# A hybrid decoder step: the lower half of the first v chunk made by GpSimd in both mixing layers

### What does this kernel compute?

```python
h = rmsnorm(x, g_norm)
p = h @ w_in                                  # columns: u 384, v 384, xb 384, q 256
a_out, v_rows = mixer_a(u, v, g_v, w_s, b_s, chunk_len)   # u * (W_s v + b), inside chunks
b_out = mixer_b(ext, n_prefix, pos0, w_pool, s_pool)      # trailing mean pooling
x_out = mixer_x(q, mk, mv)                    # cross-attention of q into memory keys and values
merged = jnp.concatenate([rmsnorm(a_out, ...), rmsnorm(b_out, ...), rmsnorm(x_out, ...)], axis=-1)
x = x + merged @ w_out
```

### Which lines change?

In each of the two layers the subtraction for chunk `c0 + 5`, the first chunk of v, moves from VectorE's program to GpSimd's, ahead of its masking of the layer's tables. GpSimd waits until the chunk's upper half is there and counts `pool_lo`. VectorE makes the maxima of the prompt scores directly after the lower half of `c0 + 4`, then waits for `pool_lo` and raises `lo_ready` for GpSimd's chunk, so that the count stays in order.

```diff
@@ semaphores
+            "pool_lo",
@@ GpSimd, in the loop over the layers
                     pool.dma_start(table[:, :], io["table"][1]).then_inc(table_in[1], 16)
                     pool.dma_start(state[:, :], io["state"][1]).then_inc(state_in[1], 16)
 
+                c = C_LAYER[l] + 5
+                pool.wait_ge(hi_ready, c + 1)
+                nc.gpsimd.tensor_tensor(wlo[:, c % SPL, :], raw[:, c % RAWS, :], whi[:, c % SPL, :].bitcast(F), ALU.subtract)\
+                    .then_inc(S["pool_lo"], 1)
                 pool.wait_ge(table_in[l], 16)
@@ VectorE, in the loop over the layers
                 pack(l)
-                lo_static(dve, c0 + 4, c0 + 5)
+                lo_static(dve, c0 + 4)
                 for n, i in enumerate((2, 3, 0, 1)):
                     dve.wait_ge(S["sc_done"], 4 * l + n + 1)
                     link(V.reduce_max(mx[:, 2 * i:2 * i + 2], bank[4 + i][:, :].rearrange("p (g m) -> p g m", g=2), AX.X))
                     V.tensor_scalar(nmx[:, 2 * i:2 * i + 2], mx[:, 2 * i:2 * i + 2], -1.0, None, ALU.mult)\
                         .then_inc(S["max_out"], 1)
+                dve.wait_ge(S["pool_lo"], l + 1)
+                dve.sem_inc(lo_ready, 1)
                 lo_static(dve, c0 + 6)
```

More of the change, by code:

```diff
@@ L275, in build @@
             "y_hi_out", "y_out", "y_last_out", "scat_done", "x_added", "fin_out",
-            "to_row_out", "from_row_out", "got_added", "zero_set", "hx_packed", "pair_in", "pair_out", "left_hi", "left_lo", "xn_blank", "xg_out", "xm_blank", "xm_turned", "ticked", "settled")}
+            "to_row_out", "from_row_out", "got_added", "zero_set", "pool_lo", "hx_packed", "pair_in", "pair_out", "left_hi", "left_lo", "xn_blank", "xg_out", "xm_blank", "xm_turned", "ticked", "settled")}
         zero_filled, x_spread, rows_in, y_saved = (sem(n) for n in ("zero_filled", "x_spread", "rows_in", "y_saved"))
```

### What did one profiled run look like?

How to read it: one execution, slowest core, us unless ns; L and a number is a source line. 1 busy time by engine, 2 the same in 40 slices (tenths; PEclk the granted TensorE clock), 3 DMA queues, 4 the chain that set the end, 5 groups by cost and what they waited for, 6 DMA issues and landing times.

```text
span 1463.9 us, 21521 instructions
## 1 busy us (share of the span) xinstructions
PE 1438.0 (98%) x7614; PEld 1224.8 (84%) x7614; DVE 1173.5 (80%) x1115; ACT 953.1 (65%) x921; POOL 114.9 (8%) x129
## 2 busy tenths in 40 slices
PE   7999999999999999999999999999999999999997
PEld 6899999999999788888888888888888887888785
DVE  6667766655565888988988888898898889889997
ACT  7546343344455777777777777777777777777774
POOL 1223111002222100000000000000000000002100
PEclk9999999999999999999999999999999999999999
DMA  9643677655423999999999999999999999999992
GB/s 359 256 149 145 236 280 259 226 193 177 179 104 116 383 364 362 373 385 365 344 412 364 357 394 367 360 375 369 372 347 399 362 361 394 358 363 358 405 397 105
DMA packets 67425, 456.31 MB, mean 312 GB/s; under 512 B 7652, under 2 KB 7946, under 8 KB 15911
## 3 DMA queue, kind: packets, MB, share of 16 engines
q1 hardware_dynamic: 59687, 427.91, 77.3%
q0 software_dynamic: 5680, 20.49, 3.7%
q10 hardware_dynamic: 2016, 7.34, 1.3%
HBM read 434.10 MB, written 21.88 MB: 311 GB/s over the span
## 4 chain that ended last, share of the span: by engine, by line
PE 93%; DVE 3%; ACT 1%; DMA 1%; issue 1%; DVEq 0%; POOL 0%; SPq 0%; ACTq 0%
PE bank L326 29%; PE bank L327 29%; PE bank L328 29%; PE bank L1893 2%; DVE wlo L314 1%; DMA raw<-in_stream 1%; ACT whi L310 1%; PE bank L1653 0%; PE bank L1522 0%; PE bank L1521 0%; ACT xn L635 0%; PE bank L1871 0%; PE bank L1825 0%; PE bank L1714 0%; PE bank L1864 0%
## 5 line engine op out<-in xcount | busy, mean ns | idle before, releaser
L314 DVE TENSOR_TENSOR wlo<-raw,whi 128x2048 fp32r<-128x2048 f32 x400 | 915.8, 2292 | 162.1 <-ACT whi L310 161.1
L310 ACT ACTIVATE whi<-raw 128x2048 fp32r<-128x2048 f32 x400 | 765.4, 1915 | 151.4 <-PE bank L328 148.1
L326 PE MATMUL bank<-whi,gT_hi 128*128 128x512 f32 x896 | 362.8, 405 | 0.0
L327 PE MATMUL bank<-wlo,gT_hi 128*128 128x512 f32 x896 | 354.9, 396 | 0.0
L328 PE MATMUL bank<-whi,gT_lo 128*128 128x512 f32 x896 | 354.2, 395 | 0.0
L328 PEld LDWEIGHTS bank<-whi,gT_lo 128*128 128x128 f32 x896 | 168.2, 188 | 39.7
L326 PEld LDWEIGHTS bank<-whi,gT_hi 128*128 128x128 f32 x896 | 168.4, 188 | 36.6 <-DVE wlo L314 0.4
L327 PEld LDWEIGHTS bank<-wlo,gT_hi 128*128 128x128 f32 x896 | 168.7, 188 | 35.7
L327 PE MATMUL bank<-wlo,eT_hi 128*128 128x512 f32 x448 | 177.4, 396 | 0.0
L326 PE MATMUL bank<-whi,eT_hi 128*128 128x512 f32 x448 | 176.3, 394 | 1.0 <-DVE eT_lo L1322 1.0
L328 PE MATMUL bank<-whi,eT_lo 128*128 128x512 f32 x448 | 177.2, 396 | 0.0
(11 more groups left out here) (255 smaller groups left out, 1436.0 us busy)
## 6 DMA issues: line engine op xcount, KB each, us to landing
raw<-in_stream SPq DMA_DIRECT2D x401, 1024.0 KB, 6.9
x_slots<-zero POOLq DMA_DIRECT2D x18, 640.0 KB, 5.9
rows_e<-x_slots ACTq DMA_DIRECT2D x7, 512.0 KB, 7.8
y_slots<-y_rows ACTq DMA_DIRECT2D x7, 512.0 KB, 8.5
const<-in_const SPq DMA_DIRECT2D x1, 1192.0 KB, 21.6
stage<-in_mem SPq DMA_DIRECT2D x2, 512.0 KB, 4.0
raw<-in_stream SPq DMA_DIRECT2D x2, 512.0 KB, 6.5
xn<-in_x_prompt SPq DMA_DIRECT2D x1, 1024.0 KB, 11.5
```

The costliest lines, as they stand in the source:

```text
L310: nc.scalar.activation(whi[:, slot % SPL, :], raw[:, slot, :], ACT.Copy).then_inc(hi_ready, 1)
L314: nc.vector.tensor_tensor(wlo[:, slot % SPL, :], raw[:, slot, :], whi[:, slot % SPL, :].bitcast(F), ALU.subtract).then_inc(lo_ready, 1)
L326: nc.tensor.matmul(out, a_hi, b_hi, start=start, stop=False, **kw)
L327: nc.tensor.matmul(out, a_hi, b_lo, start=False, stop=False, **kw)
```

### How long did it take before?

| | before |
|---|---|
| measured, median of 3 runs | 1464.36 us (1464.1 to 1466.1) |
| the profiled execution's own time | 1465.61 us |
| its span | 1463.9 us |
| TensorE (PE) busy | 1438.0 us, 98% |
| VectorE (DVE) busy | 1173.5 us, 80% |
| ScalarE (ACT) busy | 953.1 us, 65% |
| GpSimd (POOL) busy | 114.9 us, 8% |
| the chain that ended last | PE 93%, DVE 3%, ACT 1%, DMA 1% |
| lower halves by VectorE, line 314 | 400 of 128x2048, 915.8 us, 2292 ns each |
| upper halves by ScalarE, line 310 | 400 of 128x2048, 765.4 us, 1915 ns each |
| mean granted TensorE clock | 0.996 of full speed |

### What was expected?

TensorE was taken to bound the kernel; two layers' losses of 4.3 us less 1.3 us coming back gave about +7 us, so 1471.5 us, range 1465.5 to 1473.5, with a 74% chance of slower by over 0.2%.

### What happened to the run time?

The kernel now needs 0.63% more time.

The changed kernel takes 1474.56 us (median of 4 runs, 1473.15 to 1475.02) against 1464.59 us of the kernel before beside it (median of 4): 1.0063 times as long, 95% interval 1.0051 to 1.0075. It is slower by 10.0 us, where +7 us had been forecast. The profiled execution took 1475.02 us, its span is 1473.2 us.

The account below looks back on a forecast made before the run.

Parts of the forecast that it names:

- What bounds the kernel: Whole kernel: TensorE, 93% of the chain that ended last, waiting for little; it needs three things from VectorE in order.
- The time of GpSimd's instruction: GpSimd's moved subtraction over 2048 columns, in each layer: about 4.5 us, or 5.8 us in plain proportion.
- The wait per layer: TensorE's sample scores wait for VectorE's query differences, held by GpSimd some 4.5 us: about 4.3 us lost per layer.
- What comes back: VectorE's maxima, exponentials and next chunk's split run earlier; TensorE's waits of 0.4 and 0.9 us end: 1.3 us back.
- what the wait costs behind it: TensorE's work after each wait: the prediction has no term for it; its sum is 2 x 4.3 - 1.3.
- The strongest way to the other side: VectorE's short instructions first, GpSimd ending near 57 us: about 1466 us; chances within 0.2% 24%, faster 2%.

### Why was the prediction wrong in its size?

**What bounds the kernel, and that the change hurts: right.** The forecast was that GpSimd's subtraction would hold VectorE off for its whole length, that the four small sample-query differences would be caught, and that TensorE would wait for them. The profile of the changed kernel shows that: those differences took 4.99 us instead of 0.78, 4.41 us of it in the last of the four, and TensorE waited 4.1 us for them in each layer. The cause is the length of one GpSimd instruction: cut into eight instructions the same subtraction gave 1467.1 us instead of 1474.6, and left whole but with its result unused, while VectorE did the work again in its old order, it still gave 1473.8 us. The Trainium skill, page "SBUF — State Buffer", section "SBUF: two separate sides", states this as a rule: a VectorE instruction with two SBUF inputs and a GpSimd instruction that reads SBUF share one pair of ports, and whichever starts first gets it for the whole instruction. The trace agrees: GpSimd began at 49.45 us, between the starts of VectorE's third (49.44) and fourth difference (49.63), and the fourth lasted until both were done at 54.0 us.

**The time of GpSimd's instruction: right.** About 4.5 us were estimated from an addition of 288 columns, with 0.2 us of that assumed to be fixed; it took 4.53 us.

**The wait per layer: nearly right.** A loss of 4.3 us per layer was forecast. The sample scores began 3.8 us later than in the kernel before in the first layer (54.09 - 50.20, less 0.08 by which the layer's start already lagged) and 4.1 us in the second (373.92 - 365.44, less a lag of 4.34).

**What comes back: right in kind.** It was forecast that TensorE's waits for the lower half of the chunk after the first of v, 0.4 and 0.9 us, would end. They are gone.

**The step that failed: what the wait costs behind it.** The sum counted TensorE's idle time (4.3 us per layer) and put the work after it at its old speed. After idling for 4.1 us TensorE was granted its lower level, 1.2 of 2.4 GHz, for a part of the work that followed (0.50 from 54.30 to 58.70 us): the mean granted clock of the sample scores was 0.69 and 0.65, against 1.00 before, and the same matmuls took 8.01 and 8.46 us instead of 5.86 and 5.87. That is 4.7 us over both layers, and the main cause of the difference from the forecast. It is shown to be a cost of its own: with 32 unneeded matmuls inside the wait, VectorE just as late and GpSimd just as busy, the granted clock stayed at 1.00, the scores of the first layer took 5.76 us, and the kernel took 1471.3 us instead of 1474.6.

**The sum with that term:** 3.8 + 4.1 of idling and 4.7 of slow clock, less 1.3 that comes back, is +11.3 us. Later in the layers, where VectorE copies the transposed sample probabilities, the changed kernel lags by 5.3 us for the first layer (101.27 against 95.88, less 0.08) and by 5.6 us for the second (421.54 against 411.62, less 4.34), together 10.9 us. Between the spans of the two profiled executions only 9.3 us are left, and 10.0 us between the medians. The rest lies where nothing was changed: the stretch between the layers, mostly the dense feed-forward, is 1.1 us shorter in the changed kernel's execution (the lag shrinks from 5.4 to 4.3 us), and what follows the second layer is 0.6 us shorter. The change need not be the reason for the 1.1 us. From TensorE's wait at the end of the first layer's mixing (for `hT_lo`) to the second layer's prompt scores, 249.3 us passed in the profiled executions of the kernel before (114.20 to 363.51) and of the one with the added matmuls, and 248.3 us in those of the changed kernel (119.59 to 367.85), of the one with the unused result and of the one with eight pieces, whose TensorE had no long wait. The two executions with the longer stretch were 1.0 and 1.2 us above the median of their kernel. The granted clock is 1.00 in all five from 180 to 285 us; what makes the stretch shorter stays open.

**The strongest way to the other side:** that VectorE's short instructions would go first and GpSimd wait out only the long VectorE subtraction, for about 1466 us. It did not happen with one long instruction. With eight short ones the engines alternated, GpSimd needed 7.71 us for all, TensorE waited 0.4 us for the second key chunk's lower half and 1.1 us for the first v chunk, v began 2.0 us late in each layer, and the kernel took 1467.1 us. That is near the forecast of 1466 us, but by another way: VectorE's short instructions waited for single pieces.

### What carries over to other kernels?

An instruction moved to GpSimd isn't free because GpSimd is idle: look at what VectorE does during its whole length, small instructions first, and at who waits for those. If the work must go there, cut it into short instructions, so that VectorE waits for a piece and not for all of it. In this kernel that took back 7.4 of 10.0 us, but leaving the subtraction on VectorE was still 2.7 us faster. And price a new wait of TensorE by its length plus what its clock costs after it: here 4.1 us of idling cost 2.2 and 2.6 us more in the two layers, and 1.4 and 2.2 us in the kernel whose GpSimd result nobody used, so that the second price is not a fixed one.

### What did the runs show that was not expected?

- After a wait of 4.1 us TensorE worked at half its clock for a while (256 columns in 0.21 us instead of 0.12), while waits of 0.3, 0.4 and 1.1 us a layer, with the subtraction in pieces, left it at 1.00.
- Even an instruction on two columns is held: VectorE's negation of the maxima, 0.17 us alone, took 0.68 us beside GpSimd's pieces. In the changed kernel it took 1.40 us beside the end of GpSimd's masking of the tables and a fill of `xn`, which reads no tensor, and ended at 378.54 us, just behind the fill (378.51 us). In the kernel before it also ended just behind that fill (372.34 and 372.31 us). So GpSimd's reading of a tensor does not seem to be needed to hold this instruction; no run tried it. Below are GpSimd's and VectorE's timelines of the changed kernel.

```profile
373.78 3.85 POOL L471 TENSOR_SCALAR_AFFINE_SELECT table<-table 128x128 f32<-128x128 f32 x8
377.57 0.94 POOL L475 MEMSET xn<- 128x1024 f32 x1
...
377.14 1.40 DVE L1029 TENSOR_SCALAR nmx<-mx 128x2 f32<-128x2 f32 x1
```
